# Scaling the down product instead of the up product by the norm's root, with VectorE's order changed at the first factored units

**Profile.** The page is one execution under the profiler, slowest core; times in us unless marked ns, Lnnn a source line. Parts: engine busy times, 40 slices in busy tenths (PEclk is TensorE's granted clock), DMA queues, the critical chain, the costliest instruction groups (busy, mean ns, idle before and its releaser), DMA issues.

```text
span 1295.0 us, 24300 instructions
## 1 busy us (share of the span) xinstructions
PE 1270.0 (98%) x10275; PEld 1230.6 (95%) x10275; DVE 861.3 (67%) x1056; ACT 527.3 (41%) x797; POOL 350.0 (27%) x409
## 2 busy tenths in 40 slices
PE   7999999999999999999999999999999999999997
PEld 6999999999999999999999997599999999999997
DVE  4987379844789736558565537478895589637952
ACT  6544145521223422565443224246453255414543
POOL 0025623276896202000002100032230133102321
PEclk9999999999999999999999999999999999999998
DMA  6232233263213442125423656322233323223221
GB/s 185 81 89 82 82 98 98 82 131 88 83 55 85 90 91 63 53 66 153 120 83 97 203 204 225 133 82 79 84 96 85 98 82 99 83 83 96 86 62 73
DMA packets 227148, 129.95 MB, mean 100 GB/s; under 512 B 22240, under 2 KB 221392, under 8 KB 227024
## 3 DMA queue, kind: packets, MB, share of 16 engines
q1 hardware_dynamic: 223168, 123.37, 33.4%
q10 hardware_dynamic: 3872, 5.04, 1.1%
HBM read 121.42 MB, written 5.78 MB: 98 GB/s over the span
## 4 chain that ended last, share of the span: by engine, by line
PE 89%; DVE 6%; ACT 2%; issue 2%; DMA 0%; SPq 0%; DVEq 0%; ACTq 0%
PE PS L723 86%; PE PS L1315 1%; DVE wl L1967 1%; DVE xl L2076 1%; DMA AR<-in_x_prompt 0%; PE PS L791 0%; ACT wh L1453 0%; DVE PS L2055 0%; ACT gua L1599 0%; DVE PS L2221 0%; DVE Hs L2376 0%; PE PS L1401 0%; DVE gua L2151 0%; PE PS L1293 0%; PE PS L933 0%
## 5 line engine op out<-in xcount | busy, mean ns | idle before, releaser
L1453 ACT ACTIVATE wh<-raw 128x1024 fp32r<-128x1024 f32 (+1 forms) x128 | 132.2, 1033 | 377.0 <-PE PS L723 376.9
L723 PE MATMUL PS<-yh,wh 128*128 128x288 f32 x960 | 206.1, 296 | 2.5 <-DVE yl L2164 1.6
L723 PE MATMUL PS<-yl,wh 128*128 128x288 f32 x960 | 205.0, 295 | 0.0
L723 PE MATMUL PS<-yh,wl 128*128 128x288 f32 x960 | 205.0, 295 | 0.0
L1967 DVE TENSOR_TENSOR wl<-raw,wh 128x1024 fp32r<-128x1024 f32 (+1 forms) x128 | 160.1, 1251 | 62.6 <-ACT wh L1453 61.3
L723 PE MATMUL PS<-xh,wh 128*128 128x288 f32 x768 | 171.7, 305 | 0.3 <-DVEq L2146 0.2
L723 PE MATMUL PS<-xh,ARr 128*128 128x288 f32 x768 | 169.5, 296 | 0.3
L723 PE MATMUL PS<-xh,wl 128*128 128x288 f32 x768 | 164.9, 297 | 0.0
L723 PE MATMUL PS<-xl,wh 128*128 128x288 f32 x768 | 164.8, 296 | 0.0
L723 PEld LDWEIGHTS PS<-yh,wh 128*128 128x128 f32 x960 | 154.0, 188 | 4.2 <-DVE yl L2164 1.8
L723 PEld LDWEIGHTS PS<-yh,wl 128*128 128x128 f32 x960 | 154.3, 188 | 0.0
(11 more groups left out here) (370 smaller groups left out, 2217.0 us busy)
## 6 DMA issues: line engine op xcount, KB each, us to landing
raw<-in_w_ffn_gu SPq DMA_DIRECT2D x88, 512.0 KB, 3.9
raw<-in_w_ffn_down SPq DMA_DIRECT2D x32, 512.0 KB, 4.0
raw<-in_w_in SPq DMA_DIRECT2D x16, 512.0 KB, 4.1
raw<-in_w_ckv SPq DMA_DIRECT2D x16, 512.0 KB, 3.9
raw<-in_w_ffn_down SPq DMA_DIRECT2D x16, 384.0 KB, 3.4
Hs<-in_cache_mem_k SPq DMA_DIRECT2D x6, 1024.0 KB, 7.0
raw<-in_w_out SPq DMA_DIRECT2D x8, 512.0 KB, 4.0
raw<-in_w_cq SPq DMA_DIRECT2D x8, 512.0 KB, 5.1
```

Of the source, the lines that this page charges most:

```text
L723: return e.matmul(out, lhsT, rhs, start=start, stop=stop, **kw)
L1453: e.activation(wh[:, n % 2, 0:K * P], raw[:, n % 4, 0:K * P], ACT.Copy).then_inc(w_hi, 1)
```

**Timings so far.**

- Median of three executions: 1297.46 us (1296.92 to 1297.63)
- The profiled execution's own time: 1296.79 us
- Its span, first to last instruction: 1295.0 us
- TensorE busy: 1270.0 us, 98% of the span
- VectorE, ScalarE, GpSimd busy: 861.3, 527.3, 350.0 us
- Mean granted clock of TensorE: 0.997

**Reference program.**

```
def rms_norm(x, g):
    y = xf * lax.rsqrt(jnp.mean(xf * xf, axis=-1, keepdims=True) + EPS)
    return (y * g).astype(x.dtype)

def swiglu(x, w_gu, w_down):
    g, u = jnp.split(x @ w_gu, 2, axis=-1)
    return (jax.nn.silu(g) * u) @ w_down

h = x + 0.5 * swiglu(rms_norm(x, w['g_ffn1']), w['w_ffn1_gu'], w['w_ffn1_down'])
...            # u @ w_in, gated linear attention, S5 scan, w_out, cross attention
h = h + 0.5 * swiglu(rms_norm(h, w['g_ffn2']), w['w_ffn2_gu'], w['w_ffn2_down'])
y = rms_norm(h, g_final)
```

**Change tried.** In each of the 48 down blocks of the two networks VectorE now has two instructions in place of one: the down product times `R` goes from PSUM to the tile `act`, and half of `act` is added to `h`, all three operands in SBUF; the banks are freed behind the second one. In return the multiplication by `R` goes out of `finish` (32 units), and in the plain up blocks the product is multiplied by `act` straight from PSUM (12 blocks). `low_sums` of the first unit of each network moves ahead of the last plain block's `hidden`. Of the 24 matrix steps, 16 are placed in groups[4] (one behind a block, two behind the third, fourth, fifth and sixth gate blocks) and 8 in groups[5], one behind each block.

```
@@ down(g), body
-                    STT(two(hk), halves(2 * par), 0.5 if g["half"] else 1.0, two(hk), ALU.mult, ALU.add).then_inc(ps_free, 1)
+                    if g["half"]:
+                        e.wait_ge(ps_free, seq(n) + 2)
+                        mark(TTT(two(act[:]), halves(2 * par), two(R[:]), ALU.mult), "d_scaled")
+                        STT(hk, act[:], 0.5, hk, ALU.mult, ALU.add).then_inc(ps_free, 1)
+                    else:
+                        STT(two(hk), halves(2 * par), 1.0, two(hk), ALU.mult, ALU.add).then_inc(ps_free, 1)
@@ finish(v)
-                own(TTT(us[:], us[:], R[:], ALU.mult))
@@ hidden(i, n, par, g), up block
-                    TTT(two(us[:]), halves(2), two(R[:]), ALU.mult).then_inc(ps_free, 1)
+                    e.wait_ge(g_act, i + (g["f0"] + 1))
+                    TTT(two(us[:]), halves(2), two(act[:]), ALU.mult).then_inc(ps_free, 1)
                     e.wait_ge(ps_free, seq(n) + 3)
-                    e.wait_ge(g_act, i + (g["f0"] + 1))
-                    TTT(us[:], us[:], act[:], ALU.mult).then_inc(hid, 1)
+                    e.sem_inc(hid, 1)
@@ seven_group(i), down blocks
-                    STT(two(h[:, b, :]), halves(2 * (b % 2)), 0.5, two(h[:, b, :]), ALU.mult, ALU.add).then_inc(ps_free, 1)
+                    e.wait_ge(ps_free, seq(n) + 2)
+                    mark(TTT(two(act[:]), halves(2 * (b % 2)), two(R[:]), ALU.mult), "d_scaled")
+                    STT(h[:, b, :], act[:], 0.5, h[:, b, :], ALU.mult, ALU.add).then_inc(ps_free, 1)
@@ third_group(i, n, par)
-                matrix_step(3 * i + par)
-                if par:
-                    matrix_step(3 * i + 2)
+                first = 2 * i + par + (max(0, i - 2) if not par else max(0, i - 1))
+                matrix_step(first)
+                if not par and i >= 2:
+                    matrix_step(first + 1)
@@ third_down(i, n, par)
-                if 2 * i + par < 6:
-                    matrix_step(18 + 2 * i + par)
+                matrix_step(16 + 2 * i + par)
@@ FFN1, plain blocks
+                if n == 7:
+                    low_sums(0)
                 e.wait_ge(mm_done, seq(n) + 3)
                 hidden(n // 2, n, n % 2, groups[0])
...
-                elif n == 7:
-                    low_sums(0)
@@ FFN2, plain blocks
+                if b == 3:
+                    low_sums(FIRST_FFN2)
                 e.wait_ge(mm_done, seq(n) + 3)
                 hidden(i, n, b % 2, g)
...
-                if b == 3:
-                    low_sums(FIRST_FFN2)
```

**Effect.** Change in run time: +0.64%.

The changed kernel takes 1305.75 us (median of five executions, 1305.16 to 1307.75); the kernel before, beside it on the same chip, took 1297.63 us (1296.92 to 1299.55). The ratio is 1.0064, with a 95% interval of 1.0051 to 1.0077: slower by 8.1 us. The profiled execution has a span of 1304.2 us, 9.2 more than that of before.

A forecast was written before the change was run, and what follows sets the result against it. TensorE was taken as the bound, busy 98% of the span. Terms -2.8 + 9.1 + 3.0 + 0.8 + 0.3 = +10.4 on 1296.8 gave 1307.2, named as 1307.9 us with the runs' median 0.7 higher; range 1300 to 1313.

The forecast's parts named there:

- First units: First units of FFN1 and FFN2: `low_sums` wait goes, second wait grows to about 1.0; -1.4 us each, -2.8 in all.
- Passage and groups[5]: groups[4] to groups[5]: VectorE's longer rounds end the last matrix step at 439.5, so `s5_matrices` starts 9.1 us later.
- the prediction's bound without collisions: groups[5], lower bound: rounds of 4.47 fit into 4.8, last step ends at 433.0, `s5_matrices` +2.6 us.
- the second rival: groups[5]: VectorE keeps pace, rounds 4.47, `s5_matrices` 2.6 late; 1298.4 us, no change; chance 0.10.
- The clock: `s5_matrices` and perhaps the next block: low clock level behind 9 us of TensorE idle, +3.0 us (0 to +6).
- the first rival: Behind the stall: the clock does not fall or soon rises again, without the 3.0; 1304.9 us, chance 0.15.
- Tail: End of the kernel: the last addition to `h` has nothing beside it, +0.8 us (0.7 to 1.0).
- Transitions: Three places where a unit follows a down group: banks freed in about 1.7 against 1.6 us, +0.3 together.
- The other down blocks: Down blocks of 6.4 us outside groups[5]: VectorE has 2 to 3 us of work, so the extra 0.8 is covered.
- the signs of being wrong: Wait at `s5_matrices` under 4 us, VectorE idle inside groups[5], or TensorE losing time in units or other down blocks.

The follow-up runs named there:

- the run with 35 products: The changed kernel with 35 unread 128x128 matmuls on TensorE ahead of the wait for the last matrix step: 1303.49 us.
- The run of the root alone: The kernel before with the norm's root (multiplication by `R`) taken behind the down blocks alone, `low_sums` and matrix steps unmoved: 1301.47 us, ratio 1.0044.
- all steps early: The changed kernel with all 24 matrix steps in groups[4] and none in groups[5]: 1298.02 us, ratio 1.0012.

**Why the prediction was right or wrong.**

**First units, -2.8 predicted, -3.4 measured.** The order is as laid out: `low_sums` ahead of the last `hidden`, its wait gone, one collision with GpSimd shifted to the next sum (2.30 beside the 2.85), the sums ending at 81.74 (81.3 predicted) and the second wait grown to 0.85 (about 1.0). The term was 0.3 small at each unit, within its bounds.

**Passage and groups[5], +9.1 predicted, +8.7 measured in absolute time, +9.3 from where groups[4] stood.** Block 1 starts at 401.98 (402.5 predicted), the eight steps need 37.0 from there (36.95), the last ends at 438.98 (439.5), TensorE idles 8.4 us (some 9). The prediction's times are those of a trace that comes to groups[4] as the kernel before does; with the 0.65 won ahead they compare with 402.6 and 439.6. Inside the first of these two errors cancelled: block 0's addition waited 2.7 us beside GpSimd's table where 0.8 was added, and step 16 behind it did not collide at all. The mechanism is shown from two sides: without GpSimd's sums the rounds are short and the wait is 4.8 us, near the 5.0 of the prediction's bound without collisions; with the steps back in their places the stall goes. That the earlier trace rows show a collision of a step with a sum started 0.19 ahead was the row that decided against the second rival; the same margin, 0.19, stands at 415.62 and 415.81 after. The Trainium skill, SBUF — State Buffer, section "Who interferes with whom", has the rule that a VectorE instruction with two SBUF inputs contends with a GpSimd instruction that reads SBUF; the runs without the sum (2.60 to 1.35) and without the table's instruction (3.42 to 0.76) agree. In one point the trace differs from what the prediction took from there, that the first one blocks the other for its whole length: the addition ended at 399.05 and a weight's low part ran in its usual 0.94 at 398.97, while the table's instruction stands in the profile until 400.17 (as far as its times for GpSimd can be trusted).

**The clock, +3.0 predicted, +0.9 measured: the step that was mis-sized.** It fell, as forecast, but it soon rose again, which is the second half of the first rival; that rival priced it at 0, and its 1304.9 lies nearer to the 1305.75 than the forecast's 1307.9. The estimate took five microseconds of work lengthened by 0.6. Work ran at the low level for 3.3 us only, until 442.3; the first eight transposes took 1.97 against 1.04, the 64 small products behind them 2.59, against 1.94 in the run with 35 products. That is 1.6, of which the waits that `s5_matrices` had in the kernel before gave 0.7 back. The Trainium skill, TensorE: Matmul & The Clock Gate, section "The HAM clock gate", says that idleness brings half rate and activity releases it; the run with 35 products in the idle time agrees, with a granted clock of 1.00 where it was 0.50.

**Tail, +0.8 predicted, -0.2 measured: the wait came, the loss did not.** The ten products of the last norm wait 0.79 for the longer addition. But the 14 transposes behind them take 1.90 us where they took 3.25 in the kernel before, as the clock is full there. The same 14 take 1.9 in eight of the thirteen kernels, 2.4 to 2.8 in three, and 3.25 in two, of which one is the kernel before and the other the changed one with the steps put back. Kernels with and without the root's move stand in the first group, so this is not shown to be an effect of the change; what sets it is open. The prediction took the earlier trace rows as the level of that stretch in both kernels.

**Transitions, +0.3 predicted for three together, +0.3 measured for each.** The path of 1.7 us that was put against 1.6 is longer by 0.2 than worked out, three times. The run of the root alone has all three, the run of the steps alone none. The other down blocks hid their 0.8, as predicted.

**What no step had.** In the down group behind FFN2's first units TensorE took 1.2 us more than before, without a wait (last section), and the start was 0.7 later. A loss in the other down blocks is one of the signs of being wrong that the prediction named; but the run of the steps alone, whose down blocks are those of the kernel before, shows 1.1 there too. The predicted sum was +10.4, the trace has +9.2: the clock (2.1) and the tail (1.0) were priced too high and the first units win 0.6 more, the last unit 0.3, while the transitions (0.6), the passage (0.2), the pace (1.2) and the start (0.7) go the other way, so errors of both signs cancel in the sum. In the timed runs the difference is 8.1; that the pace and the start, which differ from one profile to another, make the 1.1 between the two is possible and was not shown.

**What to carry to other kernels.**

Where TensorE waits for the operands of a busy engine, ask how much of a helper's work there stands behind the last of these operands: only this part sets a wait behind the group, while anything ahead of it shifts both sides (8.40 and 8.39 us here, with 2.7 us taken off ahead). An instruction moved off PSUM into SBUF operands is not the same price: beside GpSimd it cost 0.76 or 3.42 us by where it fell, and an engine that runs at its own pace (GpSimd's tables) will meet other instructions as soon as the rest moves by 2 us. Of a change with several parts, run the parts alone: here the one that moves one instruction wins 2.5 us (1.9 of it at the first units by the trace), and the other two cost 6.5 and 5.2. But compare them stretch by stretch: a sum that fits over the whole can hide that they don't add up where they meet.

**What the runs showed of the hardware that was not expected.**

Matmuls of the same shape run at two paces at a granted clock of 1.00. Groups of TensorE's instructions in the stretch from 1000 to 1025 us (count, busy us, mean ns of one, idle before them), in the kernel before:

```profile
L723 PE MATMUL PS<-yl,wh 128*128 128x288 f32 x66 | 13.9, 292 | 0.0
```

and in the changed one:

```profile
L723 PE MATMUL PS<-yl,wh 128*128 128x288 f32 x64 | 13.7, 296 | 0.0
```

The block of 48 takes 6.24 or 6.40 us by it. The kernel before and the one with `low_sums` alone had the fast pace there, the eleven others the slow one, the kernel with only the steps moved among them; and FFN1's first down group has the slow one in all thirteen. So it is not the root's new place; what sets it stays open.

The clock can fall behind short waits as well. In groups[5] the granted clock was 0.50 behind a wait of 1.99 us (steps only), 2.38 (all steps early) and 2.75 (steps put back); behind waits of 1.58 (the kernel before) and 2.57 (root only) it stayed at 1.00. So in these runs the length of the wait alone does not settle it; what does is not shown.
